# A decoder layer on eight cores: value panels, key tiles and forgetting jobs put in another order, and the last outputs half by half

**Profiler page.** The page is one execution under the profiler, slowest core; times in us unless marked ns, Lnnn a source line. Parts: engine busy times, 40 slices in busy tenths (PEclk is TensorE's granted clock), DMA queues, the critical chain, the costliest instruction groups (busy, mean ns, idle before and its releaser), DMA issues.

```text
span 592.7 us, 6513 instructions; the slowest of 8 cores (580.3 to 592.7 us)
## 1 busy us (share of the span) xinstructions
PE 496.9 (84%) x2304; PEld 386.9 (65%) x2304; DVE 443.8 (75%) x574; ACT 273.2 (46%) x370; POOL 239.6 (40%) x133
## 2 busy tenths in 40 slices
PE   4437869998888957989989889997999999978974
PEld 1335648886666746767868656776888786557651
DVE  3618976868798886988988787689888878336674
ACT  4662323233223234664545446536466456413752
POOL 0014766776576563774721233333334324011001
PEclk9679879999999978998989999999899999987997
DMA  8759979798968399998977888976878788445791
GB/s 231 259 142 317 309 272 304 251 314 281 328 232 305 123 273 326 327 306 250 316 250 244 298 294 282 309 244 223 293 229 287 251 266 305 162 173 169 212 223 36
DMA packets 46841, 151.37 MB, mean 255 GB/s; under 512 B 5472, under 2 KB 6512, under 8 KB 46103
## 3 DMA queue, kind: packets, MB, share of 16 engines
q1 hardware_dynamic: 46745, 150.94, 78.9%
q0 software_dynamic: 32, 0.01, 0.0%
q10 hardware_dynamic: 32, 0.01, 0.0%
HBM read 150.39 MB, written 0.55 MB: 255 GB/s over the span
## 4 chain that ended last, share of the span: by engine, by line
PE 36%; DVE 27%; DMA 20%; issue 6%; ACT 5%; POOL 4%; SPq 1%; DVEq 0%; ACTq 0%
DMA w_raw<-stream 17%; DVE w_lo L1036 10%; DVE w_raw L1083 9%; PE bank L546 7%; PE bank L547 6%; PE bank L548 6%; PE bank L552 4%; PE bank L553 3%; ACT w_hi L869 3%; POOL w_lo L1362 3%; DMA x_sb<-x 3%; PE bank L575 2%; POOL h_lo L1367 1%; PE bank L816 1%; DVE prob L1249 1%
## 5 line engine op out<-in xcount | busy, mean ns | idle before, releaser
L869 ACT ACTIVATE w_hi<-w_raw 128x1024 fp32r<-128x1024 f32 (+7 forms) x209 | 187.7, 922 | 188.6 <-DMA w_raw<-stream 119.0
L1362 POOL TENSOR_TENSOR w_lo<-w_raw,w_hi 128x1024 fp32r<-128x1024 f32 (+8 forms) x61 | 145.8, 2392 | 227.8 <-ACT w_hi L869 227.6
L1036 DVE TENSOR_TENSOR w_lo<-w_raw,w_hi 128x1024 fp32r<-128x1024 f32 (+3 forms) x148 | 175.0, 1213 | 55.6 <-ACT w_hi L869 55.2
L546 PE MATMUL bank<-w_hi,h_hi 128*128 128x512 f32 (+1 forms) x192 | 73.4, 383 | 17.7 <-DVE w_lo L1036 17.6
L547 PE MATMUL bank<-w_lo,h_hi 128*128 128x512 f32 (+1 forms) x192 | 70.8, 369 | 0.0
L548 PE MATMUL bank<-w_hi,h_lo 128*128 128x512 f32 (+1 forms) x192 | 70.6, 368 | 0.0
L552 PE MATMUL bank<-w_hi,own 128*128 128x512 f32 (+2 forms) x144 | 57.1, 403 | 6.5 <-DVE w_lo L1036 6.1
L546 PE MATMUL bank<-h_hi,w_hi 128*128 128x512 f32 x112 | 46.5, 415 | 13.5 <-ACT xo_T L904 6.7
L1083 DVE CUSTOM_DVE_ANT_0 w_raw<-w_raw,c_bc,b 128x1024 f32<-128x1024 f32 x16 | 29.4, 1837 | 37.3 <-DMA w_raw<-stream 37.3
L546 PEld LDWEIGHTS bank<-w_hi,h_hi 128*128 128x128 f32 x192 | 38.1, 198 | 27.3 <-DVE w_lo L1036 14.4
L553 PE MATMUL bank<-w_lo,own 128*128 128x512 f32 (+2 forms) x144 | 53.4, 377 | 0.0
(11 more groups left out here) (216 smaller groups left out, 858.9 us busy)
## 6 DMA issues: line engine op xcount, KB each, us to landing
w_raw<-stream SPq DMA_DIRECT2D x225, 512.0 KB, 6.0
w_raw<-stream SPq DMA_DIRECT2D x34, 256.0 KB, 5.5
w_raw<-stream SPq DMA_DIRECT2D x17, 448.0 KB, 7.0
x_sb<-x SPq DMA_DIRECT2D x4, 1024.0 KB, 12.1
w_raw<-stream SPq DMA_DIRECT2D x9, 320.0 KB, 5.8
w_raw<-stream SPq DMA_DIRECT2D x8, 274.0 KB, 5.5
w_raw<-stream SPq DMA_DIRECT2D x8, 262.0 KB, 5.0
bias_t<-t_rows SPq DMA_DIRECT2D x6, 128.0 KB, 7.1
```

Of the source, the lines that this page charges most:

```text
L546: pe.matmul(dst, a_hi, b_hi, start=first, stop=False)
L869: act.activation(split(w)[0], raw(w), ACT.Copy).then_inc(hi_done, 1)
L1036: dve.tensor_tensor(lo, raw(w), hi.bitcast(F32), ALU.subtract).then_inc(lo_done, 1)
L1362: pool.tensor_tensor(lo, raw(w), hi.bitcast(F32), ALU.subtract).then_inc(pool_lo, 1)
```

**Timings so far.**

| | before |
|---|---|
| median of three runs | 593.95 us |
| profiled execution | 594.48 us |
| span of its slowest core, core 1 | 592.7 us |
| spans of all cores | 580.3 to 592.7 us |
| TensorE busy | 496.9 us (84%), 2304 matmuls |
| VectorE busy | 443.8 us (75%) |
| ScalarE busy | 273.2 us (46%) |
| GpSimd busy | 239.6 us (40%) |
| read from memory | 150.39 MB, 255 GB/s over the span |
| granted TensorE clock, core 1 | 0.937 |

**Reference program.**

```python
mod = c_act @ w_ada[l] + b_ada[l]
shift, scale, gate = jnp.split(mod, 3, axis=-1)
h = _rms_norm(x, pre_norm[l]) * (1.0 + scale[:, None]) + shift[:, None]
proj = h @ w_in[l]
(u_a, gb_a, gc_a, z_a, q_f, k_f, v_f, f_f, z_f,
 q_n, kc_n, vc_n, ks_n, vs_n, kw_n, vw_n, g_n, z_n) = _split_columns(proj)
y_a = _short_conv(u_a, gb_a, gc_a, conv_w[l])
# forgetting attention, per head
log_f = jax.nn.log_sigmoid(f_logit + b_f)
cum = lax.cumsum(log_f, axis=1)
sc = einsum('bqhd,bkhd->bhqk', qi, k) * scale
sc = sc + ci[..., :, None] - cum[:, :, None, :]
p = softmax(where(kpos <= qpos, sc, -inf))
y_f = einsum('bhqk,bkhd->bqhd', p, v)
# native sparse attention: compressed, selected and window keys
y_n = _native_sparse_attention(...)
y = concatenate([y_a * silu(z_a), y_f * silu(z_f), y_n * silu(z_n)]) @ w_out[l]
x = x + gate[:, None] * _rms_norm(y, post_norm[l])
```

**Change tried.** The second value panel holds three heads and the forget gate, the third the other three heads. The value panels are stretched over the own panels, with the forgetting queries ahead of the last two of these and key tiles 4 and 5 each directly ahead of one of these last two. The forget gate is taken up after the second panel, and the forgetting jobs follow the sparse ones at the usual step. The outputs begin with the sparse heads; the last four rows of `w_out` are taken first for the left half of the output, then for the right, and the left half's two slices are copied, summed and squared as soon as it is done. The loads of `x_again` and `g_bc` move from behind the stream into it. Parts of the diff that move buffers within SBUF or put a copy into a helper are left out.

```diff
@@ -74,10 +74,18 @@
-PANELS = [[(VS, KV, 0), (VW, KV, KV)], [(V_F, 512, 2 * KV)], [(V_F + 512, D_FOX - 512 + HF, 2 * KV + 512)]]
+HEADS_1 = HF // 2
 PVS, PVW, PVF = 0, KV, 2 * KV
-PF = PVF + D_FOX
-PW = PF + HF
+PF = PVF + HEADS_1 * HD
+PW = PVF + D_FOX + HF
+PANELS = [[(VS, KV, 0), (VW, KV, KV)], [(V_F, HEADS_1 * HD, PVF), (F_F, HF, PF)],
+          [(V_F + HEADS_1 * HD, D_FOX - HEADS_1 * HD, PF + HF)]]
+
+
+def fox_value(h):
+
+    return PVF + h * HD + (HF if h >= HEADS_1 else 0)
+
...
@@ -86,16 +94,19 @@
     (G_N, GATES + 256, [("z", CT + HF), ("z", CT + HF + 1)]),
+    (Z_N + 256, 512, [("z", CT + HF + i) for i in range(2, 6)]),
     (U_A, 512, [("u", i) for i in range(CT)]),
     (GC_A, 512, [("gc", i) for i in range(CT)]),
-    (Z_N + 256, 512, [("z", CT + HF + i) for i in range(2, 6)]),
+    (Q_F, 512, [("qf", i) for i in range(4)]),
+    (Q_F + 512, 256, [("qf", 4), ("qf", 5)]),
     (GB_A, 512, [("gb", i) for i in range(CT)]),
     (Z_A, 512, [("z", i) for i in range(CT)]),
-    (Q_F, 512, [("qf", i) for i in range(4)]),
-    (Q_F + 512, 256, [("qf", 4), ("qf", 5)]),
 ]
-QN_LAST, GATE_PANEL, U_PANEL, GC_PANEL, GB_PANEL, ZA_PANEL = 2, 3, 4, 5, 7, 8
+QN_LAST, GATE_PANEL, U_PANEL, GC_PANEL, QF_LAST, GB_PANEL, ZA_PANEL = 2, 3, 5, 6, 8, 9, 10
 NOP = len(OWN_PANELS)
...
+
+TILE_BEFORE = {9: 4, 10: 5}
...
@@ -107,7 +118,8 @@
-PANEL_STEP = (1, 1, 2)
+PANEL_STEP = (1, 1, 1)
+PANELS_OVER = 0.95
...
@@ -132,11 +144,9 @@
 GATES_TAIL, GATES_A, GATES_B = 6, 12, 28
-GATES_OVER = 0.8
-
-OUT_ORDER = [*range(CT), *range(CT + HF, KT), *range(CT, CT + HF)]
-
-N_EARLY_OUT = CT + HN - 2
+
+OUT_ORDER = [*range(CT + HF, KT), *range(CT + HF - 6, CT + HF - 4), *range(CT), *range(CT + HF - 4, CT + HF)]
+OUT_SPLIT = KT - 4
...
@@ -173,17 +183,17 @@
-    def out(order):
-        return [("out", (i, half), D // 2) for i in order for half in range(2)]
+    def chain(j):
+        return (tile("kf", TILE_BEFORE[j]) if j in TILE_BEFORE else []) + own(j)
...
                    [u for j in range(QN_LAST + 1) for u in own(j)], gate(GATES_TAIL, GATES_A))
-    units += spread_own(weave(panel(1) + panel(2), [u for j in range(QN_LAST + 1, NOP) for u in own(j)],
-                              gate(GATES_A, GATES_B), last_over=GATES_OVER))
-    units += weave([u for i in range(KF_EARLY, HF) for u in tile("kf", i)], out(range(N_EARLY_OUT)),
-                   gate(GATES_B, 2 * KT))
-    units += out(range(N_EARLY_OUT, KT))
+    units += spread_own(weave([u for j in range(QN_LAST + 1, NOP) for u in chain(j)],
+                              gate(GATES_A, GATES_B), panel(1) + panel(2), last_over=PANELS_OVER))
+    units += weave([("out", (i, half), HALF) for i in range(OUT_SPLIT) for half in range(2)], gate(GATES_B, 2 * KT),
+                   last_over=0.6)
+    units += [("out", (i, half), HALF) for half in range(2) for i in range(OUT_SPLIT, KT)]
     return units
...
@@ -234,7 +244,7 @@
 DVE_W = [w for w in range(NW) if w not in POOL_W]
-CAUSAL_AFTER = WEIGHTS[OWN_END[-1]] + NRAW
+HALF_END = last_of("out", lambda a: a[1] == 0)
 GATE_LAST = max(ADA)
...
@@ -274,20 +284,26 @@
         at(OWN_END[GC_PANEL] + TURN_LAG + TAKE + 1 + tap, "conv_tap", tap)
-    at(max(PANEL_END[2], OWN_END[-1]) + 1, "logf")
-    at(max(PANEL_END[2], OWN_END[-1]) + 6, "cum")
+    
...
     start = max(OWN_END[GATE_PANEL], OWN_END[QN_LAST], CMP_END) + TURN_LAG + 1
+    ready = start
+    for i in KF_END:
+        at(KF_END[i], "tile_out", i)
     for j, (kind, p) in enumerate(JOBS):
+        w = ready
+        if kind == "fox" and p == 0:
+            w = max(w, PANEL_END[1] + 1)
+            at(w, "logf")
+            at(w + 5, "cum")
+            w = max(w + 6, OWN_END[QF_LAST] + TURN_LAG + 4)
         if kind == "fox" and 2 * p >= KF_EARLY:
-            for i in (2 * p, 2 * p + 1):
-                at(KF_END[i], "tile_out", i)
-            w = KF_END[2 * p + 1] + 1
-        else:
-            w = start + JOB_STEP * j
-            if kind == "fox":
-                w = max(w, OWN_END[-1] + TURN_LAG + 4)
+            assert min(KF_END.values()) > w_nsa
+            w = max(w, KF_END[2 * p + 1] + 1)
+        if kind != "fox":
+            w_nsa = w + EXP
+        ready = w + JOB_STEP
         at(w, "score", j)
...
@@ -295,12 +311,20 @@
         if kind in ("cmp", "fox"):
-            at(w + MIX, "mix", p if kind == "cmp" else PAIRS + p)
-            at(w + MIXED_P, "mixed", p if kind == "cmp" else PAIRS + p)
+            late = max(w + MIX, PANEL_END[2] + 1) if kind == "fox" and p >= 1 else w + MIX
+            at(late, "mix", p if kind == "cmp" else PAIRS + p)
+            at(late, "mixed", p if kind == "cmp" else PAIRS + p)
+    for n in range(2):
+        at(HALF_END + n, "y_rows", n)
+        at(HALF_END + 1 + n, "y_sum", n)
+        at(HALF_END + 2 + n, "y_square", n)
     return tasks
...
 TASKS = plan_tasks()
+NMX_AT = max(w for w in TASKS for t in TASKS[w] if t == ("bias", 3 * PAIRS - 1))
+CAUSAL_AFTER = WEIGHTS[NMX_AT] + NRAW + 4
+END_AFTER = WEIGHTS[GATE_AT + 1] + NRAW + 3
...
@@ -525,13 +551,15 @@
-                    sp.wait_ge(unit_used, OWN_END[-1] + 1)
+                    sp.wait_ge(nmx_done, 3 * PAIRS)
                     sp.dma_start(causal[:, :], causal_in).then_inc(causal_loaded, 16)
-
-            sp.wait_ge(unit_used, H_END + 1)
-            sp.dma_start(x_again[:, :], x_own[0:OWN, :]).then_inc(end_in, 16)
-            sp.wait_ge(gate_out, 16)
-            sp.dma_start(g_bc[:, :], bass.AP(tensor=gate_dram.tensor, offset=0, ap=[[0, OWN], [1, D]])).then_inc(end_in, 16)
+                if u == END_AFTER:
+
+                    sp.wait_ge(unit_used, H_END + 1)
+                    sp.dma_start(x_again[:, :], x_own[0:OWN, :]).then_inc(end_in, 16)
+                    sp.wait_ge(gate_out, 16)
+                    sp.dma_start(g_bc[:, :], bass.AP(tensor=gate_dram.tensor, offset=0,
+                                                     ap=[[0, OWN], [1, D]])).then_inc(end_in, 16)
             for n in range(4):
...
@@ -646,9 +674,7 @@
                     if k0 == 0:
-                        pe.wait_ge(own_staged, NOP)
-                        if i > KF_EARLY:
-                            pe.wait_ge(tile_done, i - KF_EARLY)
+                        pe.wait_ge(own_staged, min(j for j in TILE_BEFORE if TILE_BEFORE[j] == i))
                     for k in range(k0, k0 + step):
...
@@ -672,6 +698,8 @@
                             pe.wait_ge(own_staged, 1 if j == QN_LAST else j)
+                        if j in TILE_BEFORE:
+                            pe.wait_ge(tile_done, TILE_BEFORE[j] - KF_EARLY + 1)
                     dst = bank[o_bank(j)]
...
@@ -796,12 +824,12 @@
                     pe.wait_ge(mix_read, i)
-                if i == PAIRS:
-                    pe.wait_ge(panel_act, 2 * len(PANELS))
-                    pe.wait_ge(panel_dve, 2 * len(PANELS))
+                if i >= PAIRS:
+                    pe.wait_ge(panel_act, 4 if i == PAIRS else 6)
+                    pe.wait_ge(panel_dve, 4 if i == PAIRS else 6)
                 if i >= PAIRS:
                     for half in range(2):
-                        v0 = PVF + (2 * (i - PAIRS) + half) * HD
+                        v0 = fox_value(2 * (i - PAIRS) + half)
                         for s in range(ST):
...
@@ -817,6 +845,17 @@
+
+            def y_sum(n):
+
+                if n == 0:
+                    pe.wait_ge(own_staged, NOP)
+                    pe.wait_ge(mix_read, 2 * PAIRS)
+                    pe.wait_ge(nmx_done, NJ)
+                    pe.wait_ge(turned, len(TURN))
+                pe.wait_ge((y_act, y_dve)[n % 2], n // 2 + 1)
+                pe.matmul(bank[4 + n][0:OWN, :], stack[:, 0:OWN], y_rows[:, n * S:(n + 1) * S],
+                          start=True, stop=True).then_inc(y_mm, 1)
...
@@ -847,16 +886,11 @@
-
-            pe.wait_ge(tile_done, HF - KF_EARLY)
-            pe.wait_ge(mix_read, 2 * PAIRS)
-            pe.wait_ge(nmx_done, NJ)
-            pe.wait_ge(turned, len(TURN))
-            for n in range(4):
-                pe.wait_ge((y_act, y_dve)[n % 2], n // 2 + 1)
-                pe.matmul(bank[4 + n][0:OWN, :], stack[:, 0:OWN], y_rows[:, n * S:(n + 1) * S],
-                          start=True, stop=True).then_inc(y_mm, 1)
+                    elif name == "y_sum":
+                        y_sum(i)
+
+            y_sum(2)
+            y_sum(3)
...
@@ -1004,16 +1053,9 @@
-
-            for n in (0, 2):
-                act.wait_ge(unit_used, NW - 1 + n // 2)
-                act.activation(y_rows[:, n * S:(n + 1) * S], bank[n][:, :], ACT.Copy).then_inc(y_act, 1)
-            for n in range(4):
-                act.wait_ge(y_mm, n + 1)
-                if n >= 1:
-                    act.wait_ge(y_sqd, n)
-                act.activation(y_sq_out[:, :], bank[4 + n][0:OWN, :], ACT.Square,
-                               accum_out=y_sq[:, n:n + 1]).then_inc(y_sqd, 1)
+            y_rows_out(2)
+            y_square(2)
+            y_square(3)
```

(37 more changed lines are left out.)

**Effect.** Change in run time: +3.8%.

The changed kernel takes 616.18 us (615.48 to 616.24, four runs) where the kernel before took 594.02 us beside it: a ratio of 1.038, 95% interval 1.036 to 1.040. It is slower by 22 us. Medians here are over all runs, while ratios and their intervals leave out the runs that fell into a slower state of the chip.

What follows compares the result with a forecast made beforehand. The prediction took TensorE, close to full over the middle, as the bound, with gains only where it stands still. 593.95 - 5.5 - 2.8 + 2 = 587.6 us; it predicted 587.5 us, range 580 to 594.5 us.

Steps and rivals of the forecast that it cites:

- the same matmuls and the same bytes, so it can only gain where TensorE now stands still: From 480 to 540 us: TensorE, busy 51.20 us, could do that work in 54.3 us; about 5.5 us won.
- the 54.3 us of that working: From 480 to 540 us: time for 51.20 us of TensorE work at the earlier rate, about 56.6 us busy of 60.
- The closing sums: Behind the last output matmul: two of four sums (5.54 us) and two squares move ahead; about 2.8 us gained.
- The costs: Four waiting turns on the bank shared by key tiles and own panels, plus eight more smaller panel transfers: 2 us.
- The turns on the shared bank: Last two key tiles and own panels wait for copies, four turns; an earlier such wait was 1.2 us; within the 2 us.
- The end loads in the stream: Gate broadcast and second read of x, ahead of the last loads: at best a microsecond off 10.42 us, counted as nothing.
- The strongest way to the slow side: Among the panels before 480 us: VectorE becomes the limit, low parts cost another 8.5 us, about 596 us; slower had 0.13.
- the 18.1 us that it started from: TensorE's waits at one line for low-part subtractions in the kernel before; the forecast put half of it at 8.5 us.

**Why the prediction was wrong.**

The forecast was 587.5 us, a gain of 6.5 us. Measured were 616.18 us against 594.02, a loss of 22 us. Its sum was 5.5 us won from idle time and 2.8 us at the closing sums, less 2 us of costs.

- **The step that failed: "the same matmuls and the same bytes, so it can only gain where TensorE now stands still", worth 5.5 us.** It priced the stretch from 480 to 540 us by TensorE's idle time alone and didn't ask what TensorE's work there was covering. The output rows have little TensorE work per byte: four matmuls, about 0.93 us at one per 0.23 us, for 512 KB. A key tile's unit has the same 512 KB and 24 matmuls, about 5.5 us. Before, tiles, the third forgetting job and outputs were woven into one stretch of 92.9 us, in which TensorE was busy for 79.2 and the DMA share was 0.67. (60 less the 54.3 us of that working is 5.7, not 5.5, which hardly moves the sum.)
- **The main cause of the 22 us.** The change moved the last two key tiles and the third forgetting job in front of the outputs, where TensorE was nearly full already (175.8 of 186.1 us busy from 300 us to the first output), so all of it was paid for there: the first output matmul came 56.2 us later. The outputs that were left ran at 264 GB/s with a DMA share of 0.85, and their stretch shrank by only 31.5 us, though 37.0 us of TensorE work had left it, with TensorE still for 19.2 of 61.4 us. With the key tiles and the third forgetting job woven among the outputs again (and the loads of `x_again` and the gate row behind the stream, which alone gave 614.44 us), the changed kernel took 596.91 us, 1.002 of the kernel before (0.997 to 1.007). That one placement is the loss. How much of it belongs to the tiles and how much to the job that follows them was not separated.
- **What the placement cost, term by term.** Averaged over the eight cores, the kernel after is 19.0 us longer. TensorE stands still for 6.8 us more ahead of the outputs and 5.0 us more in them, and is busy for 6.7 us more with the same matmuls. The granted clock fell from 0.97 to 0.94 ahead of the outputs and from 0.94 to 0.89 in them. With the tiles and the job woven back, busy time and clock were those of the kernel before again (255.9 against 256.1 us, 0.97 and 0.94). The forecast counted no standstill and no clock as a price of the move. What lowered the clock ahead of the outputs stays open. In the outputs the matmuls behind one 5.41 us wait started 0.43 us apart instead of 0.23.
- **What held the outputs.** With half of the output units' bytes left out, the changed kernel took 607.12 us, 9 us less, and the kernel before 590.20 us, 4 us less. So the transfers bound the outputs where they stand alone and were mostly covered where they were woven. They are not the only limit: at half the bytes VectorE was busy for 44.3 of the 52.3 us of that stretch, at 1.23 us for each unit's low part.
- **The closing sums, priced at 2.8 us: the size was partly luck.** On the slowest core the time from the last output matmul to the end fell from 13.7 to 10.7 us. But the 5.54 us of eight sums, of which the forecast took half, were measured at the lower clock, behind a wait of 2.6 us. On two cores of the kernel before, with waits of 1.5 and 0.4 us just ahead, the eight sums took 3.65 us and the whole step 11.8 us. Moving four of them forward is worth 1.1 us there and 2.3 us on average over the cores. The 596.91 us variant has the short closing step too, 10.7 us, and is no faster than the kernel before; what took the gain back was not isolated.
- **The costs, priced at 2 us: too small.** The turns on the shared bank were as cheap as said: TensorE waited 0.4 us for the copy of a key tile and 0.6 us for a staged own panel. But four waits that the forecast didn't name came to 10.9 us ahead of the outputs: 3.3 us for the third panel's values ahead of a mix, 2.9 us for a softmax result, and 2.6 and 2.1 us for results of own panels at the transposition. The last two vanished when the tiles and the job went back.
- **The end loads in the stream, counted as nothing: right within the noise, though the chain spoke against it.** The chain showed 6.27 us for the gate row and 12.18 us for the next weights. With these loads behind the stream again the ratio stayed 1.038 (1.028 to 1.049), and a landing of 12.69 us stood in the chain all the same. Adding the loads to the kernel before gave 1.001, but there the queue waited only 0.2 us for the gate row, against 4.2 us.
- **The strongest way to the slow side was named wrongly.** It was VectorE among the panels, whose low parts would come late. There VectorE became less loaded, 158.8 us busy of 242.4 against 152.7 of 186.1, and TensorE's matmuls waited for its low parts for 5.7 us up to the first output, against 11.1 before. (Half of the 18.1 us that it started from is 9, not 8.5.) Its other results did come late, by the 10.9 us above. The main danger lay in the stretch that the work was taken from.

**What to carry to other kernels.**

Where one ordered stream feeds the matrix engine, rate each kind of unit by engine time per byte, and keep the heavy kinds among the light ones: 0.93 us of matmuls per 512 KB can't cover a transfer that takes about 2.0 us at the 264 GB/s seen here (an estimate from those two numbers), while 5.5 us covers its own and leaves 3.5 us for the units beside it. Before moving work out of a stretch with idle time, compute what is left there from its bytes and its conversions too, not only from the engine that was busiest. Count the clock too: in this case TensorE, in the order with the longer standstills, was busy 6.7 us longer with the same matmuls, at a lower granted clock. A long transfer on the chain is a suspect and no proof; take away its supposed cause, and look whether the transfer is still there.

**What the runs showed of the hardware that was not expected.**

- A landing of 12.18 us near the end of the load queue was not made by the two loads and the 4.2 us wait in front of it: with these moved behind the stream the chain held one of 12.69 us, and the output stretch took 62.3 us on the slowest core instead of 61.4 (58.3 instead of 59.9 us on average over the cores).
- The same eight closing sums took 5.54 us on a core that had just waited 2.6 us, and 3.65 us on two others, where TensorE had the higher clock. A term read from one core's chain can hold the clock in it.
- GpSimd's share of a conversion can cost more than it frees. At 2.4 us against 1.23 us for a full unit, giving it eight of 32 output units in the changed kernel cost 6 us (616.18 to 622.26 us; the ratio to the kernel before rose from 1.038 to 1.045). The Trainium skill, "GPSIMD Engine Reference", section 3.1, "Elementwise — side-by-side cycle accounting", has a two-input addition about 1.96 times slower than on VectorE. The subtraction here, 2.35 to 2.40 us in most cases against 1.23 us, agrees.
